# Picking experts between the groups of a state scan, with the scan's products in narrow groups

**Profile.** One profiled execution on the slowest core, in us unless ns is written; L12 is line 12 of the kernel. 1 busy time (PEld: TensorE's weight loads), 2 busy tenths in 40 slices (PEclk: granted clock), 3 DMA queues, 4 the chain that ended last, 5 costly groups with the idle time before them and its releaser, 6 DMA issues. The chain is left out here.

```text
span 2747.5 us, 23941 instructions
## 1 busy us (share of the span) xinstructions
PE 1899.7 (69%) x7848; PEld 894.3 (33%) x7848; DVE 1583.2 (58%) x3816; ACT 298.5 (11%) x691; POOL 1328.0 (48%) x1480
## 2 busy tenths in 40 slices
PE   7999788954452666678677577765655669566687
PEld 4477655741350000012333224431112437001112
DVE  2387942587999565543549738797444532833311
ACT  2133211110000000001100102100012100000000
POOL 0011520215455777755665445744554542577772
PEclk9999989976555666679898796866877865699999
DMA  4332234528999999999999999998999987999994
GB/s 144 107 108 69 81 102 132 167 86 320 403 394 333 409 410 409 409 406 400 369 405 402 361 377 358 404 386 304 398 381 350 338 315 264 388 409 409 409 408 183
DMA packets 325769, 859.15 MB, mean 313 GB/s; under 512 B 26825, under 2 KB 93337, under 8 KB 325617
## 3 DMA queue, kind: packets, MB, share of 16 engines
q0 software_dynamic: 184320, 671.17, 62.6%
q1 hardware_dynamic: 141326, 186.46, 19.7%
HBM read 845.25 MB, written 12.17 MB: 312 GB/s over the span
## 5 line engine op out<-in xcount | busy, mean ns | idle before, releaser
L2032 DVE SCALAR_TENSOR_TENSOR arena<-arena,banks 128x1024 f32<-128x1024 f32 x640 | 762.7, 1219 | 498.1 <-DMA arena<-peer_u,arena 492.5
L1057 PE MATMUL banks<-arena 128*32 128x512 f32 x2560 | 700.5, 730 | 323.5 <-DMA arena<-peer_v,arena 313.2
L2348 POOL DMA_INDIRECT arena<-peer_v,arena x640 | 610.6, 954 | 454.9 <-PE banks L1057 230.4
L2348 POOL DMA_INDIRECT arena<-peer_u,arena x640 | 606.1, 947 | 445.3 <-issue 221.6
L1057 PEld LDWEIGHTS banks<-arena 128*32 128x32 f32 x2560 | 92.3, 117 | 801.9 <-DMA arena<-peer_v,arena 654.8
L850 PE MATMUL banks<-wring,uT 128*128 128x512 f32 (+3 forms) x448 | 222.8, 648 | 114.1 <-DMA wring<-w_q 35.3
L533 PE MATMUL banks<-cst,arena 128*128 128x128 f32 (+6 forms) x498 | 77.1, 304 | 159.7 <-DVE arena L1918 44.5
L850 PEld LDWEIGHTS banks<-wring,uT 128*128 128x128 f32 (+1 forms) x448 | 80.0, 188 | 260.4 <-issue 162.1
L561 PE MATMUL banks<-wring,uT 128*128 128x512 f32 (+1 forms) x320 | 144.8, 611 | 0.8 <-DVE uT L1848 0.8
L602 PE MATMUL banks<-uT,wring 128*128 128x320 f32 x512 | 139.1, 433 | 0.0
L804 PEld LDWEIGHTS banks<-uT,wring 128*128 128x128 f32 x768 | 122.2, 252 | 50.1 <-issue 50.1
(11 more groups left out here) (234 smaller groups left out, 2008.0 us busy)
## 6 DMA issues: line engine op xcount, KB each, us to landing
wring<-peer_w_query SPq DMA_DIRECT2D x40, 1024.0 KB, 15.2
wring<-ssm_w_in SPq DMA_DIRECT2D x24, 1024.0 KB, 7.3
wring<-w_q SPq DMA_DIRECT2D x18, 1024.0 KB, 20.8
wring<-ssm_w_out SPq DMA_DIRECT2D x16, 1024.0 KB, 8.9
wring<-ple_w_gate SPq DMA_DIRECT2D x12, 1024.0 KB, 11.8
arena<-peer_u,arena POOLq DMA_INDIRECT x640, 11.4
arena<-peer_v,arena POOLq DMA_INDIRECT x640, 12.2
out_sample_ssm<-arena SPq DMA_DIRECT2D x16, 512.0 KB, 5.5
```

Source lines behind the costliest of these rows:

```text
L1057: mm = pe.matmul(sums(t, at, half), place_of(t, at), rows_buf[:, k, half * 512:(half + 1) * 512], start=at < spots(t), stop=False, skip_gr ...
L2032: dve.scalar_tensor_tensor(rows_buf[:, k, :], rows_buf[:, k, :], 1.0, u_now, ALU.mult, ALU.mult, accum_out=pact[:, n % 2, at:at + 1]).then ...
L2348: pool.indirect_dma_start(rows_buf[:, k, :], None, tables[kind], bass.IndirectOffsetOnAxis(ap=rows, axis=0))\
```

**Starting point.**

| what | value |
|---|---|
| time, median of 3 | 2747.12 us (2745.54 to 2748.09) |
| time of the profiled execution | 2749.31 us, span 2747.5 us |
| busy TensorE products / VectorE / GpSimd | 1899.7 / 1583.2 / 1328.0 us |
| gathers (queue software_dynamic) | 671.17 MB of 859.15 MB moved |
| mean DMA rate over the span | 313 GB/s |

**Task.**

```python
y = y + jnp.einsum('btgn,bghpn->btghp', c_c, h) * jnp.exp(cum)[..., None]
h = h * jnp.exp(cum[:, -1])[..., None, None] + jnp.einsum('bsgn,bsgh,bsghp->bghpn', b_c, tail, xdt_c)
```

```python
top_s, top_i = lax.top_k(s, kk)                      # kk = 16, two halves of 128 keys
cand = top_s[:, :, 0, :, None] + top_s[:, :, 1, None, :]
best_s, best_j = lax.top_k(cand.reshape(blk, PEER_HEADS, kk * kk), kk)
gate = jax.nn.softmax(best_s, axis=-1)
ue, ve = expert_u[idx], expert_v[idx]
coef = gate * jax.nn.gelu(jnp.einsum('td,thkd->thk', xb, ue))
out = jnp.einsum('thk,thkd->td', coef, ve)
```

**Modification.** The samples' read of the states (`inter`) multiplied 64 columns for each of 8 sequences; it now multiplies 32 columns, four column places in turn, so that two heads' pairs lie in the upper and lower half of the bank. The update of the states (`hupd`) took 64 rows for each half of the sequences; it now takes the 32 rows that belong to the half. The queries of the prompt are made in groups 2 to 4 instead of 2 to 5. VectorE picks tile 0's pairs in groups 3, 4 and 5 (two in 5), closes tile 0's selection in group 6 and picks two of tile 1's pairs there. Phase 0 keeps the last two picks of tile 1.

```diff
-        SIDE_STEPS = (max(2 + select_steps(1), LATE_STEPS), ...)
+        SIDE_STEPS = (LATE_STEPS, ...)
 # TensorE, sample_states(g)
-                for i in range(2):
-                    for b in range(8):
-                        mm = pe.matmul(bank[0:64, i * 128:(i + 1) * 128], ctm[:, g % 2, b, :], h0T[:, i, b, :],
-                                       start=(b == 0), stop=(b == 7))
+                for b in range(4):
+                    for i in range(2):
+                        for c in range(2):
+                            at = 64 * i + 32 * c
+                            mm = pe.matmul(bank[at:at + 32, 0:128], ctm[:, g % 2, 4 * c + b, 32 * c:32 * c + 32],
+                                           h0T[:, i, 4 * c + b, :], start=(b == 0), stop=(b == 3))
...
-                        mm = pe.matmul(bank[:, :], xdtt[0:64, x, i * 128:(i + 1) * 128],
-                                       bm[0:64, 4 * q:4 * q + 4, :], start=True, stop=True)
+                        mm = pe.matmul(bank[:, :], xdtt[own, x, i * 128:(i + 1) * 128],
+                                       bm[own, 4 * q:4 * q + 4, :], start=True, stop=True)
 # TensorE, after_sample_turn(g)
-                if 2 <= g < 6:
-                    first_queries(g - 2)
-                if 3 <= g < 7:
-                    first_scores(g - 3)
+                    first_queries(0)
+                if g == 3:
+                    first_queries(1)
+                    first_scores(0)
+                    first_queries(2)
+                    first_scores(1)
+                if g == 4:
+                    first_queries(3)
+                    first_scores(2)
+                if g == 5:
+                    first_scores(3)
+                if g == 6:
+                    pe.wait_ge(*dve_done.at(("expert", 0, 0, 3)))
+                    transposes(("idx", 0, 0), [(0, pick1)])
+                if g >= 6:
+                    scores(0, 1, range(2 * g - 12, 2 * g - 10))
 # SyncE
-                    load_weights(sp, load_index[("out", 0, 0)] + (8, 10, 14, 16, 18, 20)[g])
+                    load_weights(sp, load_index[("out", 0, 0)] + (8, 10, 14, 18, 20, 20)[g])
 # VectorE, after_sample_turn(g)
-                if g >= 4:
-                    advance(pick_quad(0, 0, g - 4))
+                if g in (3, 4):
+                    advance(pick_quad(0, 0, g - 3))
+                if g == 5:
+                    advance(pick_quad(0, 0, 2))
+                    advance(pick_quad(0, 0, 3))
+                if g == 6:
+                    advance(finish_select(0, 0))
+                    advance(pick_quad(0, 1, 0))
+                    advance(pick_quad(0, 1, 1))
...
+                        s(dve.tensor_tensor(heads(y[:, 0:128]), heads(bank[0:64, 0:128]),
+                                            spread(ex[0:R, t, 4 * g:4 * g + 2], 64), ALU.mult))
+                        freeing(dve.tensor_tensor(heads(y[:, 128:256]), heads(bank[64:128, 0:128]),
+                                                  spread(ex[0:R, t, 4 * g + 2:4 * g + 4], 64), ALU.mult), ("inter", t, g))
 # VectorE, beside phase 0
             def first_select():
-                yield from finish_select(0, 0)
-                yield from select(0, 1)
+                for q in (2, 3):
+                    yield from pick_quad(0, 1, q)
+                yield from finish_select(0, 1)
```

More of the change, by code:

```diff
@@ L375, in build @@
         LATE_STEPS = 9 + 5 + 9
-        SIDE_STEPS = (max(2 + select_steps(1), LATE_STEPS), select_steps(2), chain_steps(0), chain_steps(1), chain_steps(2), 11, 11)
+        SIDE_STEPS = (LATE_STEPS, select_steps(2), chain_steps(0), chain_steps(1), chain_steps(2), 11, 11)
         SEL = 11328
@@ L636, in sample_states @@
                     for q in range(2):
+                        own = slice(32 * q, 32 * q + 32)
                         bank = claim(pe, ("hupd", 2 * g + i, q))
-                        mm = pe.matmul(bank[:, :], xdtt[0:64, x, i * 128:(i + 1) * 128],
-                                       bm[0:64, 4 * q:4 * q + 4, :], start=True, stop=True)
+                        mm = pe.matmul(bank[:, :], xdtt[own, x, i * 128:(i + 1) * 128],
+                                       bm[own, 4 * q:4 * q + 4, :], start=True, stop=True)
                         mm.then_inc(*full(("hupd", 2 * g + i, q)))
@@ L1097, in first_select @@
             def first_select():
-                yield from finish_select(0, 0)
-                yield from select(0, 1)
+                for _ in range(10):
+                    yield
+                yield from finish_select(0, 1)
             def beside(ph):
@@ L1396, in take_sub_keys, with finish_select @@
                 freeing(act.activation(skT, bank[:, 0:256].rearrange("p (c k) -> p c k", c=2), ACT.Copy), ("sk", l))
+            def finish_select(l, t):
+                x, n = (3 * l + t) % 2, HPT[t] * TOPK
+                act.wait_ge(*dve_done.at(("gate_in", l, t, HPT[t] // 2 - 1)))
+                s(act.activation(pgate[:, x, 0:n], pgate[:, x, 0:n], ACT.Exp), act_done, ("gate_exp", l, t))
+                yield
+                yield
             def after_sample_turn(g):
@@ L1407, in after_sample_turn, with take_first_queries @@
                         take_turned("ffn0", t)
[L1408 to L1413, removed]
+                    take_first_queries(0)
+                if g == 3:
+                    take_first_queries(1)
+                    take_score(0, 0, 0)
+                    take_first_queries(2)
+                    take_score(0, 0, 1)
+                if g == 4:
+                    take_first_queries(3)
+                    take_score(0, 0, 2)
+                if g == 5:
+                    take_score(0, 0, 3)
+                if g == 6:
+                    advance(finish_select(0, 0))
+                if g >= 6:
+                    for q in range(2 * g - 12, 2 * g - 10):
+                        take_score(0, 1, q)
+            def take_first_queries(n):
+                for b in range(4 * n, 4 * n + 4):
+                    bank = filled(act, ("q", b))
+                    freeing(act.activation(qT[:, b, :], bank[:, 0:256], ACT.Copy), ("q", b))
             decay_exp(0)
@@ L1440, in _ @@
                                  accum_out=gvar[0:R, t, g:g + 1]), act_done, ("gsq", t, g))
[L1442 to L1447, removed]
             def select(l, t, first=0):
@@ L1920, in pick_quad, with take_indices, finish_select @@
                 yield
+            def take_indices(l, t):
+                bank, x = filled(dve, ("idx", l, t)), (3 * l + t) % 3
+                if t < 2:
+                    freeing(dve.tensor_scalar(rowsel[:, x, :], bank[:, 0:128], float(l * EXPERTS), None, ALU.add), ("idx", l, t))
+                else:
+                    s(dve.tensor_scalar(rowsel[0:64, x, 0:64], bank[0:64, 0:64], float(l * EXPERTS), None, ALU.add))
+                    freeing(dve.tensor_scalar(rowsel[64:128, x, 0:64], bank[0:64, 64:128], float(l * EXPERTS), None, ALU.add),
+                            ("idx", l, t))
+                tell(("rowsel", l, t))
+            def finish_select(l, t):
+                yield
+                H, x = HPT[t], (3 * l + t) % 2
+                g = pgate[:, x, 0:H * TOPK].rearrange("p (h k) -> p h k", h=H)
+                dve.wait_ge(*act_done.at(("gate_exp", l, t)))
+                s(dve.tensor_reduce(stt2[:, 0:H], g, AX.X, ALU.add))
+                s(dve.reciprocal(stt2[:, 8:8 + H], stt2[:, 0:H]))
+                s(dve.tensor_tensor(g, g, spread(stt2[:, 8:8 + H], TOPK), ALU.mult))
+                take_indices(l, t)
+                yield
             def after_sample_turn(g):
@@ L1967, in _ @@
                     bank = filled(dve, ("inter", t, g))
-                    freeing(dve.tensor_tensor(heads(y), heads(bank[0:R, 0:256]), spread(ex[0:R, t, 4 * g:4 * g + 4], 64),
-                                              ALU.mult), ("inter", t, g))
+                    if t == 1:
+                        freeing(dve.tensor_tensor(heads(y), heads(bank[0:R, 0:256]), spread(ex[0:R, t, 4 * g:4 * g + 4], 64),
+                                                  ALU.mult), ("inter", t, g))
+                    else:
+                        s(dve.tensor_tensor(heads(y[:, 0:128]), heads(bank[0:64, 0:128]),
+                                            spread(ex[0:R, t, 4 * g:4 * g + 2], 64), ALU.mult))
+                        freeing(dve.tensor_tensor(heads(y[:, 128:256]), heads(bank[64:128, 0:128]),
+                                                  spread(ex[0:R, t, 4 * g + 2:4 * g + 4], 64), ALU.mult), ("inter", t, g))
                     s(dve.tensor_tensor(y, y, dxs[0:R, x, :], ALU.add))
@@ L1989, in _ @@
             tell("scan_over")
[L1991 to L2011, removed]
             def select(l, t, first=0):
```

**Estimate beforehand.** Bounds: until 628.7 us gathers wait for the samples' scan, then DMA engines carry the time. A first-gather shift of +14 us less a 15 us return gave -1 us, about 2746 us; range 2732 to 2765 us.

**Outcome.** Slower: a run takes 0.69% more time than it did.

| | before | after |
|---|---|---|
| time, median of 5 runs each | 2747.82 us | 2763.82 us |
| ratio, 95% interval | | 1.0069 (1.0051 to 1.0088) |
| span of the profiled execution | 2747.5 us | 2762.0 us |
| first gather issued | 628.7 us | 657.7 us |
| copy that opens the second stretch of gathers | 867.4 us | 878.6 us |

The account below looks back on a forecast made before the run.

Parts of the forecast that it names:

- a shift of 14 us: First row gather: forecast to start later by +14 us, rounded from the work put ahead of it and the time saved there.
- a return of 15: Stretch behind the first gather: a higher gather rate was to give back 15 us.
- no change: Whole kernel: +14 - 15 = -1 us, about 2746 us; chance 0.28 for within 0.2%.
- the end moves with the first gather, less the return: Whole kernel: the end moves by the first gather's shift, less what the stretch behind gains in rate; bytes stay the same.
- at most 21: Gathers from 628 to 900 us: a full rate, 409 instead of 377 GB/s, can return 21 us at most.
- the gain of 20 us from the narrow products: TensorE's read and update of the states: overlapping narrow products were to save 20 us over eight groups.
- +40: VectorE ahead of the first gather: two more picks and closing the first tile's selection were to add 40 us.
- -10: First pick on VectorE: it could start some 10 us sooner, while TensorE makes queries.
- two times 18.2: VectorE's two added picks: one pick of a pair of heads was reckoned at 18.2 us.
- +4: VectorE ahead of the first gather: closing the first tile's selection was estimated at some 4 us.
- the 4 us a group: TensorE per group: read saves 2.3 us and update 1.85, about 4 us; about half where VectorE waits for its blocks.
- it ends at 2764 us if the narrow products do not overlap: Slower case, no overlap of narrow products: shift about 32 us, return still 15, kernel about 2764 us; slower had chance 0.34.

**Why the prediction was wrong.**

**What cost the time.** The change puts two more picks of VectorE ahead of the first row gather and so starts the gathers, which carry the rest of the kernel, 29 us later (657.7 instead of 628.7 us); the relief behind gives only some 10 to 15 us back. The kernel with all of the change but four picks in the scan instead of six starts its gathers at 626.5 us and takes 2743.3 us, a ratio of 0.9983 to before against 1.0069 with six. The forecast was a shift of 14 us, a return of 15 and so no change; what failed is the size of the shift.

**That the end moves with the first gather, less the return: right.** With nothing but 40 operations of VectorE that change no result added ahead of the end of the scan in the kernel before, the first gather came 31.3 us later, and the time rose by 1.14%, some 31 us. In the 48 us before 628 us the changed kernel moves 33 GB/s, from 900 to 1200 us both kernels move 409: work put ahead of the first gather is paid at full length. A small shift did not show as clearly: with the narrow products alone the first gather came 3.4 us sooner and the time stayed.

**That the relieved stretch returns 15 us of at most 21: about right, if anything high.** Two picks fewer, and no closing of the first tile's selection, beside the first stretch raise its rate: from 658 to 900 us the changed kernel moves 396 GB/s, the kernel before 381. Its profile ends 14.5 us later with a shift of 29, so 14.5 us came back there; by the ratio of the times (19 us) and against the kernel with the 40 added operations it is some 10 us.

**That 14 us would be the shift of the first gather: wrong, it was 29.** The step that failed is the gain of 20 us from the narrow products. With them alone in the kernel before, the first gather came 3.4 us sooner and the time stayed (ratio 1.0005, 0.9991 to 1.0019); with wide products put back into the changed kernel the gather came 5.3 us later. The forecast's terms, +40, -10 and -20, also add up to +10 and not to the +14 that it went on with, which was nearer to the measured shift without a reason given.

The other two terms, +40 for two picks and the closing and -10 for the earlier start, came out close together: 29 of shift plus the 5 us of the narrow products is 34, against the 30 forecast. Each alone did not, and that they made up for each other is luck. The two picks with their scores cost 31 us, not the 36 of two times 18.2; in the changed kernel the two picks of the second tile take 16.4 and 15.5 us, and in the kernel before the last two take 15.6 us each, so the price was read from a long one. The earlier start and the closing, with the moved queries, were put at -10 and +4: against the kernel before with the narrow products alone, the kernel with four picks, which has these moves besides, starts its gathers 1.2 us later (626.5 instead of 625.3 us), though its first pick starts 13.5 us sooner.

**Why the narrow products did not pay.** They do overlap: the read of the states falls from 3.68 to 1.08 us, the update from 3.70 to 1.99. The Trainium skill, in "TensorEngine Tiling (Array Packing)", section Theoretical Speedup, allows up to four times where the small dimension is 32 or less; the trace agrees for the read, 3.4 times. The forecast counted 20 us of these savings, of the 4 us a group, as time of the path. In group 3 they turned into a wait: the next product needs an operand that VectorE builds after its own chain of decays, which was ready at 486.6 us, against 486.7 before, and TensorE, done early, waited 1.89 us for it, where it had not waited before. And the queries behind the wait took 15.77 instead of 14.08 us, at a mean granted clock of 0.89 instead of 1.00. Of 4.3 us less work in that group 0.7 us were left. The same holds beyond that group. With the narrow products alone in the kernel before, TensorE's waits for this operand in the groups 1 to 7 add up to 29.5 us, against 15.1 before, and behind a new wait the update itself could lose its gain. Group 6 with the narrow products alone, then before:

```profile
568.86 3.78 PE L641 MATMUL banks<-arena 32*128 32x512 f32 x8 [2.96 <-DVE arena L1948]
```

```profile
570.84 3.70 PE L638 MATMUL banks<-arena 64*128 64x512 f32 x8
```

The granted clock was 0.50 in the first of these rows and 1.00 in the second, so the narrow update took as long as the wide one. In the last two groups of the changed kernel TensorE waits for VectorE in any case:

```profile
610.66 1.08 PE L633 MATMUL banks<-arena 128*32 128x128 f32 x32 [0.85 <-ACT arena L1463]
639.72 3.79 PE L641 MATMUL banks<-arena 32*128 32x512 f32 x8 [27.97 <-DVE arena L2006]
```

In these rows of the changed kernel's last group the read has long ended when the update starts, after 27.97 us of idle time, behind two picks. With wide products put back into the changed kernel the wait there is 24.75 us: what the read saves, the wait takes. The update behind the wait does count: it takes 3.79 us, the wide one there 7.19, both at a granted clock of 0.50. It ends at 643.5 us, the wide one at 648.8: 5.3 us sooner, as much as the first gather moved. The Trainium skill, in "TensorE: Matmul & The Clock Gate", Part 1, says that the slower clock is TensorE's default and that activity releases it; the trace agrees for group 3, since during its queries the clock fell in the three kernels with narrow products, where TensorE had waited 1.9 us, and stayed at 1.00 in the three with wide ones, where it had not.

**That it ends at 2764 us if the narrow products do not overlap: the right time for the wrong reason.** The kernel took 2763.8 us and the shift, 29 us, was near the 32 us of that case, but the products overlap; it was the path that did not get shorter. That the two times agree is luck.

**What to carry to other kernels.**

In this kernel work moved ahead of the point at which a saturated stream starts cost its full length (a delay of 31.3 us reached the end as some 30), and relief behind that point is worth at most what the stream still lacks to its full rate; compare the two from the rates of the two stretches before moving anything. Before a faster operation is counted, look at what the next one waits for besides it: here the operand of another engine came no sooner, so 4.3 us of saved product work left 0.7 in the group that was followed.

**What the runs showed of the hardware.**

Products of 32 rows that alternated between two row places overlapped by nearly two: 8 entries of 32x512 took 1.99 us, against 3.70 us for 64x512, both at a granted clock of 1.00. Behind a wait of 2.96 us, at a granted clock of 0.50, the same 8 narrow entries took 3.78 us. A wait of under 2 us, together with the shorter product work around it, was enough in this place for the following 64 query products to run 1.7 us longer; with narrow products alone in the kernel before the same 15.77 us returned, and with wide products in the changed kernel the 14.08 us.
